# Two feed-forward units by plain products in place of one, and another order of weight casts, rests and sums around them

## The chip, the cores and the metric

The kernel runs on one core of one Trainium2 chip. The metric is the device time of one execution in microseconds (us), and the median of a few executions is compared.

## The reference, cut to what matters

One layer of a decoder step for 1,056 tokens (1,024 of a prompt and 32 sampled). The mixers ahead of the output projection stay as they are; the change sits in what follows:

```python
x = x + jnp.concatenate([conv_o, pool_o, nsa_o], axis=-1) @ w_out
gu = rmsnorm(x, g2) @ w_gu                                  # w_gu: 1024 x 5632, gate half and up half
return x + (jax.nn.silu(gu[..., :D_FF]) * gu[..., D_FF:]) @ w_down   # D_FF = 2816
```

After it comes a final RMSNorm. All of it is float32.

## The kernel before

**Exact products in three passes.** TensorE reads every float32 operand as a rounded high part (`...H`) and the rest that rounding leaves (`...L`). A product is high x high + high x low + low x high. ScalarE makes the high part of a weight block (a *cast*, `wHs`), VectorE the rest (`wLs`).

**Units.** The 2,816 hidden columns are cut into 22 units `F` of 128. A unit needs a gate and an up product: 128 output rows, 1,024 input rows (8 slices `k`), 1,056 tokens. Unit 0 is computed plainly: `first_gu` (gate, three chunks of 352 tokens in banks 0 to 2) and `first_up` (up, banks 3 to 5), each 8 x 3 x 3 = 72 matmuls of 352 columns. Units 1 to 21 (`gu_step`) use a seven-product scheme on a 2 x 2 split (gate/up rows by halves of the input rows by halves of the tokens): seven products `p` = 0 to 6, each 4 x 3 x 2 = 24 matmuls of 264 columns. It needs four sums of the tokens' halves (`tF[0..3]`, built by `combine`, cast to `tH`, rests `tL` by `rest_t`, order 1, 2, 0, 3), and for each unit four sums of weight blocks (`sum_w`). After every second unit comes a `dn_step` item: eight steps of the down projection, added to `yT`.

**Weights.** A ring of four slots holds *halves*, numbered through the program: half `h` is cast (`round_half`) once the matmuls on half `h`-4 are done, its rest follows (`rest_half`), and TensorE waits for that rest. `first_up` reads halves 0 to 3; unit 1 reads 4 to 17, two to a product.

**Order.** Every engine runs its queue in the order of the code. One list `FSTEPS` of steps (a product, or one step of the down projection) is walked by TensorE, ScalarE (casts, then `act_post`) and VectorE (`weights`, then `dve_post`). What unit 0 still needs of VectorE and ScalarE, and what the four sums need, is placed by hand between the first steps. GpSimd multiplies the up parts by the row's scale (`hid`, `parts`). Program PSUM pairs psA to psD (`pair`) are used in turn by job number. After the last step the last two units' down projection (`last_product`) runs with weights `lH`, `lL`, its results are added to `yT`, turned (`last_turn`) and stored.

Of the kernel before, what the change touches and what calls it, by code (L numbers as in the profile page):

```python
# [14 lines left out]
F32 = mybir.dt.float32  # L15
# [286 lines left out]

def ffn_steps():

    steps, half, job, part = [], 4, 0, 2 * KD + 3
    used = {h: ("third_mm", 2 * KD + h + 1) for h in range(3)}
    used[3] = ("unit_mm", WB + 2)
    for kind, F in ffn_items():
        for p in range(NPROD if kind == "u" else KD):
# [14 lines left out]
NJOBS = FSTEPS[-1][4][-1] + 1  # L324
STEP_OF = {j: t for t, x in enumerate(FSTEPS) for j in x[4]}
# [12 lines left out]
def raw_places():  # L338

    free, places, loads = [(k, 0) for k in (2, 3, 4, 0, 1)], {}, [16] * NRAW  # L340
    for kind, F in ffn_items():
        mine = FSTEPS[FIRST[kind, F]:FIRST[kind, F] + (NPROD if kind == "u" else KD)]
        last = [rest_count(x[3][-1]) for x in mine]
        names = ("A11", "A12", "A21", "A22", "X") if kind == "u" else range(4)
# [7 lines left out]
        for name, p in ((("A11", 2), ("A21", 3), ("X", 4), ("A12", 5), ("A22", 6)) if kind == "u" else  # L352
                        [(b, 2 * b + 1) for b in range(4)]):
            free.append((got[name], last[p]))
# [30 lines left out]
def build(nc, A, out):  # L385
    ctx = ExitStack()
    with ctx:
# [157 lines left out]
        tF = [at(f"tF{k}", [P, KH, TH], l)[:, :, :] for k, (_, l) in enumerate(T_AT)] + [at("tF3", [P, KH, TH], A_AT[1])[:, :, :]]  # L545
# [78 lines left out]

        def a_slot(F):

            return F % NASLOT if F < KF - 1 else NASLOT
# [5 lines left out]
        def job_pair(j):  # L633

            return (3 + j) % 4

        def raw_of(kind, F, p):

            if kind == "d":
                return RAWS[kind, F, p // 2]  # L640
            return RAWS[kind, F, ("A11", "A12", "A11", "A21", "X", "A12", "A22")[p]]

        def raw_half(kind, F, p, x):

            slot = raw_of(kind, F, p)[0]
            if kind == "d":
                return rawd[slot][:, :, P * (p % 2):P * (p % 2) + P]
            return rawg[slot][:, 2 * x:2 * x + 2, :]
# [3 lines left out]
        def _(sp):  # L652
# [184 lines left out]
            def load_block(kind, F, name, src):  # L837
# [8 lines left out]
                dst = (rawg if kind == "u" else rawd)[slot]  # L846
                sp.dma_start(dst[:, :, :], src).then_inc(s[f"load_in{slot}"], 16)

            for kind, F in ffn_items():
                if kind == "u":  # L850
# [25 lines left out]
        def _(pe):  # L876
# [445 lines left out]
            def first_up():  # L1322

                for k in range(KD):
                    h = k // 2
                    if k % 2 == 0:
                        pe.wait_ge(s["wL_done"], rest_count(h))
                    for wt, mv in ((wHs, gH), (wHs, gL), (wLs, gH)):
                        for n, (at, cw) in enumerate(chunks):
                            if k == 0 and wt is wHs and mv is gH:  # L1330
                                pe.wait_ge(s["out_ev"], 3 * (KD - 1) + n + 1)
                                pe.wait_ge(s["rest_ev"], 3 * (KD - 1) + n + 1)
                                if n == 2:
                                    pe.wait_ge(s["sd_done"], 3)
                            mm = pe.matmul(bank[3 + n][:, 0:cw], wt[:, h, k % 2, :], mv[:, k, at:at + cw],
                                           start=(k == 0 and wt is wHs and mv is gH), stop=(k == KD - 1 and wt is wLs))
                    if k == KD - 1:
                        mm.then_inc(s["unit_mm"], 1)
                    elif k % 2:
                        mm.then_inc(s["third_mm"], 1)  # L1340

            def job_free(j):

                if j == 0:
                    pe.wait_ge(s["sd_done"], 3)
                elif j == 1:
                    pe.wait_ge(s["t_done"], 2)
                elif j == 2:
                    pe.wait_ge(s["t_done"], 3)
                    pe.wait_ge(s["hid_done"], 1)  # L1350
                elif j == 3:
                    pe.wait_ge(s["hid_done"], 3)
                else:
# [3 lines left out]
                    elif p == 0:  # L1357
                        pe.wait_ge(s["act_part"], 3 + 3 * (F - 1) + 1)
                    else:
                        pe.wait_ge(s["u_sum"], 7 * (F - 1) + (None, 1, 2, 3, 5, 6, 7)[p])  # L1360

            def gu_step(F, p, halves, j):
# [4 lines left out]
                if F == 1 and p in (2, 3, 4, 6):  # L1367
# [12 lines left out]
            def dn_step(f, m, h, jobs):  # L1380

                if m == 0:
                    pe.wait_ge(s["aL_done"], 3 + 2 * (2 * f + 1))
# [14 lines left out]
            first_up()  # L1398
            for kind, F, p, halves, jobs in FSTEPS:
                if kind == "u":  # L1400
# [4 lines left out]
            def last_product(q):  # L1405
# [3 lines left out]
                if q == 0:  # L1409
                    pe.wait_ge(s["aL_done"], 3 + 2 * (KF - 1))  # L1410
# [43 lines left out]
        def _(sc_):  # L1454
# [295 lines left out]
            sc_.wait_ge(s["unit_mm"], WB + 1)  # L1750
            sc_.wait_ge(s["t_form"], 3)
            sc_.copy(tH[2], tF[2]).then_inc(s["t_gain"], 1)
            for n in range(3):
                sc_.wait_ge(s["t_done"], n + 1)
                sc_.activation(hid[:, n, :], hid[:, n, :], ACT.Silu).then_inc(s["act_part"], 1)
            sc_.copy(tH[0], tF[0]).then_inc(s["t_gain"], 1)

            def round_half(kind, F, p, x, h):

                if kind == "d":  # L1760
# [3 lines left out]
                elif x == 0:  # L1764
# [3 lines left out]
                    else:  # L1768
                        sc_.wait_ge(s["w_sum"], 4 * (F - 1) + {2: 3, 3: 2, 4: 1, 5: 4}[p])
# [4 lines left out]
            def round_a(F, th):  # L1774

                k = a_slot(F)
                sc_.wait_ge(s["hid_done"], 3 + 2 * (F - 1) + (2 - th))
# [3 lines left out]
                elif F == 1:  # L1781
                    sc_.wait_ge(s["t_form"], 8)
                sc_.copy(aHs[k][:, TH * th:TH * th + TH], parts[:, 3 if th else 2, :]).then_inc(s["aH_done"], 1)  # L1783

            def act_post(t):

                if t == -1:
                    for n, (at, cw) in enumerate(chunks):
                        sc_.wait_ge(s["hid_done"], n + 1)
                        sc_.copy(aHs[0][:, at:at + cw], hid[:, n, :]).then_inc(s["aH_done"], 1)  # L1790
# [3 lines left out]
                if kind == "u" and p == 0:  # L1794
                    if F == 1:
                        sc_.wait_ge(s["aL_done"], 3)
                    else:
                        sc_.wait_ge(s["hid_done"], 3 + 2 * (F - 2) + 1)
                    sc_.wait_ge(s["unit_mm"], job_count(jobs[0]))
                    sc_.copy(flat2(parts[:, 0, :]), pair[job_pair(jobs[0])]).then_inc(s["act_part"], 1)  # L1800
                elif kind == "u" and p in (2, 6):
                    sc_.wait_ge(s["t_done"], 3 + 2 * (F - 1) + (1 if p == 2 else 2))
# [50 lines left out]
        def _(dve):  # L1853
# [420 lines left out]
            for n, (c0, cw) in enumerate(chunks):  # L2274
                dve.tensor_tensor(hid[:, n, :], bank[n][:, 0:NCH], rstdB[:, c0:c0 + cw], ALU.mult).then_inc(s["t_done"], 1)
            combine(tF[3], lo, KH, tF[1])
            rest_t(1, KH + 1)
# [11 lines left out]
            def weights(kind, F, p, halves):  # L2289

                if kind == "u":
                    a11, a12, a21, a22, both = (rawg[RAWS[kind, F, n][0]] for n in ("A11", "A12", "A21", "A22", "X"))
                    done = 4 * (F - 1)
# [18 lines left out]
            def rest_a(F, th):  # L2312

                k, cols = a_slot(F), slice(TH * th, TH * th + TH)
                dve.wait_ge(s["aH_done"], 3 + 2 * (F - 1) + (2 - th))
# [3 lines left out]
            def hidden(F, th):  # L2319

                gate, up = parts[:, 0 if th else 1, :], parts[:, 3 if th else 2, :]
                dve.wait_ge(s["act_part"], 3 + 3 * (F - 1) + (3 if th else 2))
                dve.wait_ge(s["up_scaled"], 3 + 2 * (F - 1) + (2 - th))
                dve.tensor_tensor(up, gate, up, ALU.mult).then_inc(s["hid_done"], 1)  # L2324

            def dve_post(t):

                if t == -1:
                    dve.wait_ge(s["unit_mm"], WB + 2)
                    for n in range(3):  # L2330
                        dve.wait_ge(s["up_scaled"], n + 1)
                        dve.tensor_tensor(hid[:, n, :], bank[3 + n][:, 0:NCH], hid[:, n, :], ALU.mult).then_inc(s["hid_done"], 1)
                    for n, (c0, cw) in enumerate(chunks):
                        dve.wait_ge(s["aH_done"], n + 1)
                        dve.tensor_tensor(aLs[0][:, c0:c0 + cw], hid[:, n, :], aHs[0][:, c0:c0 + cw].bitcast(F32), ALU.subtract
                                          ).then_inc(s["aL_done"], 1)
                if t < 0:
                    return
# [7 lines left out]
                elif p:  # L2346
                    ps, done = pair[job_pair(jobs[0])], 7 * (F - 1)
# [12 lines left out]
                    if p == 1:  # L2360
                        dve.wait_ge(s["act_part"], 3 + 3 * (F - 1) + 1)
                        dve.wait_ge(s["hid_done"], 3 + 2 * (F - 1))
# [4 lines left out]
                    elif p == 3:  # L2367
                        dve.wait_ge(s["u_sum"], done + 2)
                        dve.wait_ge(s["aL_done"], 3 + 2 * (F - 1))
# [18 lines left out]
            for t, (kind, F, p, halves, jobs) in enumerate(FSTEPS):  # L2388
                weights(kind, F, p, halves)
                if t == 0:  # L2390
                    rest_t(2, KH + 2)
                dve_post(t - 2)
                if t == 2:
                    rest_t(0, KH + 3)
                if t == 3:
                    rest_t(3, KH + 4)
            for t in range(len(FSTEPS) - 2, len(FSTEPS)):
                dve_post(t)
            for h in range(2):
# [3 lines left out]
                                  ).then_inc(s["wL_done"], 1)  # L2403

# [49 lines left out]
        def _(pool):  # L2454
# [180 lines left out]
            for n, (c0, cw) in enumerate(chunks):  # L2635
                pool.wait_ge(s["act_part"], n + 1)
                pool.tensor_tensor(hid[:, n, :], hid[:, n, :], rstdB[:, c0:c0 + cw], ALU.mult).then_inc(s["up_scaled"], 1)
            for i in range(KF - 1):
                for q, th, count in ((3, 1, 4), (2, 0, 7)):
                    pool.wait_ge(s["u_sum"], 7 * i + count)  # L2640
# [50 lines left out]
```

## Time and profile before

| | |
|---|---|
| median of 3 runs | 1447.3 us (1445.84 to 1448.63) |
| the profiled execution | 1446.65 us |
| its span in the profile | 1444.8 us (1.85 us lie around it) |
| TensorE busy | 1384.1 us, 96% |
| VectorE, ScalarE, GpSimd busy | 1010.8, 578.3, 455.8 us |

The span is the time from the first to the last instruction. Busy times of the engines overlap. TensorE's matmuls are pipelined: one takes longer than the distance to the next, so paces are read from start to start.

### The profile page before, as it was taken

The page shows a single profiled execution, that of the slowest core. Times are in us where ns is not written, and L with a number is a line of the kernel's source. Part 1 is how long each engine was busy: PE and PEld are TensorE (multiplying, and loading weights), DVE is VectorE, ACT ScalarE, POOL GpSimd, SP SyncE. Part 2 cuts the span into 40 slices and gives each one's busy share as a digit, 9 for nine tenths or more (in the row PEclk, how much of TensorE's full clock was granted, in tenths as well). Part 3 has the DMA queues.
Part 4 walks back from the last instruction along what each step waited for, and adds up shares of the span by engine and source line. Part 5 has one row for each costly group of instructions (what it writes and reads, how often), then busy time and mean ns, then how long its engine had stood idle before and what let it go on. Part 6 is the DMA issues. An engine that isn't in the chain of part 4 may idle for free. (4 is left out here: it accounts for less than half of the span.)

```text
span 1444.8 us, 26021 instructions
## 1 busy us (share of the span) xinstructions
PE 1384.1 (96%) x10175; PEld 1312.9 (91%) x10175; DVE 1010.8 (70%) x1634; ACT 578.3 (40%) x1231; POOL 455.8 (32%) x432
## 2 busy tenths in 40 slices
PE   6999999898999999899989999999999999999996
PEld 5999998757888888799979999999999999999996
DVE  5589953316788888622697777786877777687866
ACT  5222124336777777532532323232332323232324
POOL 1103400477989889444310001010100001010114
PEclk9999999999999999999999999999999999999998
DMA  8831113944111010133111112121111112111213
GB/s 210 190 81 45 42 38 86 302 139 104 45 44 30 16 45 16 48 75 101 30 30 60 52 39 67 43 60 37 59 38 52 59 43 62 45 55 34 60 44 121
DMA packets 155626, 99.24 MB, mean 69 GB/s; under 512 B 35682, under 2 KB 150329, under 8 KB 155425
## 3 DMA queue, kind: packets, MB, share of 16 engines
q1 hardware_dynamic: 153009, 88.71, 22.1%
q0 software_dynamic: 2496, 8.88, 2.3%
q8 instruction: 81, 1.33, 0.4%
q14 instruction: 40, 0.33, 0.1%
HBM read 78.33 MB, written 13.19 MB: 63 GB/s over the span
## 5 line engine op out<-in xcount | busy, mean ns | idle before, releaser
L2641 POOL TENSOR_TENSOR parts<-parts,rstdB 128x528 f32<-128x528 f32 x42 | 64.0, 1524 | 588.3 <-DVE parts L2352 588.3
L1772 ACT CAST wHs<-rawg 128x256 fp32r<-128x256 f32 x294 | 119.1, 407 | 306.1 <-PE psD L1376 52.7
L2282 DVE TENSOR_TENSOR wLs<-rawg,wHs 128x256 fp32r<-128x256 f32 x294 | 126.1, 447 | 99.6 <-ACT wHs L1772 98.9
L2176 DVE TENSOR_TENSOR probL<-psC,probH 128x512 fp32r<-128x512 f32 x132 | 90.0, 688 | 35.3 <-ACT probH L1559 33.7
L2611 POOL TENSOR_SCALAR wide<-wide,small 128x128 f32<-128x128 f32 (+7 forms) x64 | 109.9, 1735 | 6.8 <-DVE small L2168 6.5
L1973 DVE SCALAR_TENSOR_TENSOR ybuf<-glu,convw,ybuf 128x1296 f32<-128x1296 f32 x60 | 103.1, 1762 | 0.7
L2611 POOL TENSOR_SCALAR narrow<-narrow,small 128x640 f32<-128x640 f32 (+4 forms) x64 | 93.9, 1485 | 20.2 <-DVE small L2168 20.2
L1559 ACT CAST probH<-psC 128x512 fp32r<-128x512 f32 x132 | 76.8, 585 | 33.6 <-PE psC L879 32.8
L2287 DVE TENSOR_TENSOR rawg<-rawg,rawg 128x512 f32<-128x512 f32 x84 | 70.0, 833 | 0.7
L1209 PE MATMUL psD<-probH,vS 128*128 128x512 f32 x132 | 63.2, 479 | 0.8 <-DVE probL L2176 0.8
L1772 ACT CAST wHs<-rawd 128x256 fp32r<-128x256 f32 x80 | 31.3, 402 | 68.4 <-PE psA L1393 21.3
L879 PE MATMUL psC<-cpk,narrow 128*128 128x128 f32 (+1 forms) x296 | 46.0, 276 | 6.9 <-DVE probL L2176 4.8
L1210 PE MATMUL psD<-probL,vS 128*128 128x512 f32 x132 | 52.2, 395 | 0.0
L2282 DVE TENSOR_TENSOR wLs<-rawd,wHs 128x256 fp32r<-128x256 f32 x80 | 52.0, 650 | 0.0
L879 PE MATMUL psC<-cpk,wide 128*128 128x128 f32 x320 | 48.3, 274 | 2.5 <-DVE probL L2176 2.5
L934 PE MATMUL psA<-xH,zH 128*128 128x352 f32 x144 | 47.5, 330 | 1.7 <-DVE zL L1942 1.7
L2127 DVE TENSOR_REDUCE nmax<-psA 128x1 f32<-128x640 f32 (+7 forms) x64 | 44.0, 693 | 5.7 <-PE psA L1186 3.9
L1783 ACT CAST aH<-parts 128x528 fp32r<-128x528 f32 x42 | 26.7, 635 | 53.0 <-DVE parts L2324 53.0
L2127 DVE TENSOR_REDUCE nmax<-psB 128x1 f32<-128x640 f32 (+7 forms) x64 | 45.1, 709 | 3.8 <-PE psB L1186 2.3
L879 PEld LDWEIGHTS psC<-cpk,narrow 128*128 128x128 f32 (+1 forms) x296 | 33.8, 140 | 15.0 <-DVE probL L2176 8.3
L934 PE MATMUL psA<-xH,zL 128*128 128x352 f32 x144 | 46.8, 325 | 0.0
L934 PE MATMUL psA<-xL,zH 128*128 128x352 f32 x144 | 46.6, 324 | 0.0
(516 smaller groups left out, 4720.8 us busy)
## 6 DMA issues: line engine op xcount, KB each, us to landing
rawg<-in_w_gu SPq DMA_DIRECT2D x84, 256.0 KB, 2.9
rawd<-in_w_down SPq DMA_DIRECT2D x40, 256.0 KB, 2.7
zraw<-in_w_in SPq DMA_DIRECT2D x12, 512.0 KB
xa<-in_x_prompt SPq DMA_DIRECT2D x8, 512.0 KB, 8.6
pages<-in_cache_cmp_kv SPq DMA_DIRECT2D x32, 128.0 KB, 2.4
qS<-qH SPq DMA_DIRECT2D x32, 128.0 KB, 2.4
qS<-qL SPq DMA_DIRECT2D x32, 128.0 KB, 2.4
xs<-in_x_prompt SPq DMA_DIRECT2D x8, 512.0 KB, 3.8
```

The costliest lines, as they stand in the source:

```text
L879: return pe.transpose(dst, src, ident[0:n, 0:n])
L934: mm = pe.matmul(bank[3 * (m % 2) + n][:, 0:w], wt[:, m % 2, k, :], mv[:, k, c0:c0 + w], start=(k == 0 and wt is zH and mv is xH), stop=(k ...
L1209: pe.matmul(bank[6 + g], vS[:, kt, vc:vc + P], probH[:, slot, :], start=first, stop=False)
L1559: op = sc_.copy(dst, srcfn(bank[turn_bank(u)]))
L1772: sc_.copy(wHs[:, h % NRING, :, :], raw_half(kind, F, p, x)).then_inc(s["wH_done"], 1)
L1973: op = dve.scalar_tensor_tensor(out=y, in0=x, scalar=w, in1=y, op0=ALU.mult, op1=ALU.add)
L2127: dve.tensor_reduce(nmax[:, job % 4:job % 4 + 1], p_scores(n, r)[:, 0:g_width(n)], AX, ALU.min).then_inc(s["score_in"], 1)
L2176: dve.tensor_tensor(probL[slot][:, :], bank[turn_bank(UNIT[key])], probH[:, slot, :].bitcast(F32), ALU.subtract).then_inc(s["pl_done"], 1)
L2282: dve.tensor_tensor(wLs[:, h % NRING, :, :], raw_half(kind, F, p, x), wHs[:, h % NRING, :, :].bitcast(F32), ALU.subtract).then_inc(s["wL_d ...
L2287: dve.tensor_tensor(out[:, :, :], a[:, :, :], b[:, :, :], op).then_inc(s["w_sum"], 1)
L2611: pool.tensor_scalar(p, p, precs[q % 4][:, r:r + 1], None, ALU.mult).then_inc(s["scaled"], 1)
L2641: pool.tensor_tensor(parts[:, q, :], parts[:, q, :], rstdB[:, TH * th:TH * th + TH], ALU.mult).then_inc(s["up_scaled"], 1)
```

## The change

The number of plain units goes from one to two (`NSTD` = 2). Unit 1 becomes a kind "s" of two steps: gate into banks 0 to 2, up into banks 3 to 5, each 72 matmuls of 352 columns through four halves of the ring (4 to 7 and 8 to 11). Its four weight blocks are used as loaded, without sums. The seven-product scheme starts with unit 2. Around these two steps the hand-placed work is put in another order, the fourth sum's place in memory moves to the third `aH` slot, and the pairs of PSUM banks are counted from the first seven-product step (`JU`). After the last step, each half of `lL` is written ahead of one of the last two steps' adds.

The diff, cut (in the parts left out the counters `3 + 2 * (F - 1)` become `DONE(F)`, and `F - 1` becomes `F - NSTD`). The units and TensorE:

```diff
-NPROD, NRING, NRAW, NASLOT = 7, 4, 5, 3
+NPROD, NRING, NRAW, NASLOT, NSTD = 7, 4, 5, 3, 2
...
-        items.append(("u", F))
+        items.append(("u" if F >= NSTD else "s", F))
...
-        tF = [at(f"tF{k}", [P, KH, TH], l)[:, :, :] for k, (_, l) in enumerate(T_AT)] + [at("tF3", [P, KH, TH], A_AT[1])[:, :, :]]
+        tF = [at(f"tF{k}", [P, KH, TH], l)[:, :, :] for k, (_, l) in enumerate(T_AT)] + [at("tF3", [P, KH, TH], A_AT[2])[:, :, :]]
...
-            return (3 + j) % 4
+            return (3 + j - JU) % 4
...
+            def plain(par, halves, free):
 
                 for k in range(KD):
-                    h = k // 2
+                    h = halves[k // 2]
                     if k % 2 == 0:
                         pe.wait_ge(s["wL_done"], rest_count(h))
...
             first_gu()
-            first_up()
+            plain(1, range(4), first_up).then_inc(s["unit_mm"], 1)
             for kind, F, p, halves, jobs in FSTEPS:
-                if kind == "u":
+                if kind == "s":
+                    done = "hid_done" if p else "t_done"
+                    plain(p, halves, lambda n: pe.wait_ge(s[done], 3 * (F - 1) + n + 1)).then_inc(s["unit_mm"], 1)
+                elif kind == "u":
                     gu_step(F, p, halves, jobs[0])
```

ScalarE's walk through the steps:

```diff
                 for x, h in enumerate(halves):
                     round_half(kind, F, p, x, h)
-                act_post(t - 2)
-                if t == 2:
-                    sc_.wait_ge(s["unit_mm"], WB + 2)
+                    if t == 0 and x == 1:
+                        plain_silu(0)
+                    elif t == 0 and x == 2:
+                        round_sum(2)
+                if t in (0, 3):
+                    plain_a(t // 3)
+                    if t == 0:
+                        round_sum(0)
+                elif t == 1:
+                    plain_silu(1)
+                elif t == 4:
+                    sc_.wait_ge(s["unit_mm"], WB + 4)
                     sc_.wait_ge(s["t_form"], 4)
                     sc_.copy(tH[3], tF[3]).then_inc(s["t_gain"], 1)
+                act_post(t - 2)
```

VectorE's, in `weights` and in its walk:

```diff
                 for x, h in enumerate(halves):
                     rest_half(kind, F, p, x, h)
+                    if kind == "s" and p and x < 2:
+                        rest_t(2 - 2 * x, KH + 2 + x)
+                    elif kind == "s" and p == 0 and x == 2:
+                        combine(tF[3], lo, KH, tF[1])
...
                 weights(kind, F, p, halves)
-                if t == 0:
-                    rest_t(2, KH + 2)
-                dve_post(t - 2)
-                if t == 2:
-                    rest_t(0, KH + 3)
-                if t == 3:
+                if t in (0, 3):
+                    plain_up(t // 3)
+                    if t == 0:
+                        rest_t(1, KH + 1)
+                elif t == 1:
+                    plain_gate(1)
+                if t >= 4:
+                    dve_post(t - 2)
+                if t == 5:
                     rest_t(3, KH + 4)
-            for t in range(len(FSTEPS) - 2, len(FSTEPS)):
-                dve_post(t)
             for h in range(2):
                 c = slice(512 * h, 512 * h + 512)
                 dve.wait_ge(s["wH_done"], LASTW + h + 1)
                 dve.tensor_tensor(lL[:, :, c], lraw[:, :, c], lH[:, :, c].bitcast(F32), ALU.subtract
                                   ).then_inc(s["wL_done"], 1)
+                dve_post(len(FSTEPS) - 2 + h)
```

`plain_gate`, `plain_up`, `plain_silu`, `plain_a` and `round_sum` are new names for work that stood written out in place: the gate parts by the scale into `hid`, the up products into `hid` and the rests `aL`, the Silu, the casts `aH`, and the cast of one sum.

**VectorE, from the end of unit 0's gate parts on.** The numbers behind the names are buffers: `rawg_160` to `rawg_164` the five weight blocks, `tF_154` to `tF_157` the sums 0 to 3. Before:

```order
L2255 SCALAR_TENSOR_TENSOR tF_157<-featT,small,tF_155 128x528 x4
L2264 TENSOR_TENSOR tL_152<-tF_155,tH_149 128x2112 [waits t_form,t_gain]
L2282 TENSOR_TENSOR wLs<-rawg_162,wHs 128x256 [waits wH_done] x2
L2287 TENSOR_TENSOR rawg_161<-rawg_164,rawg_160 128x512 [waits load_in0,load_in4]
L2287 TENSOR_TENSOR rawg_164<-rawg_164,rawg_162 128x512 [waits w_sum]
L2264 TENSOR_TENSOR tL_153<-tF_156,tH_150 128x2112 [waits t_form,t_gain]
L2282 TENSOR_TENSOR wLs<-rawg_163,wHs 128x256 [waits wH_done] x2
L2287 TENSOR_TENSOR rawg_162<-rawg_161,rawg_162 128x512 [waits w_sum]
L2332 TENSOR_TENSOR hid<-psB,hid 128x352 [waits up_scaled,unit_mm]
```

And of the change, the same place:

```order
L2337 TENSOR_TENSOR wLs<-rawg_162,wHs 128x256 [waits wH_done] x2
L2337 TENSOR_TENSOR wLs<-rawg_163,wHs 128x256 [waits wH_done]
L2294 SCALAR_TENSOR_TENSOR tF_157<-featT,small,tF_155 128x528 x4
L2337 TENSOR_TENSOR wLs<-rawg_163,wHs 128x256 [waits wH_done]
L2326 TENSOR_TENSOR hid<-psB,hid 128x352 [waits up_scaled,unit_mm]
L2326 TENSOR_TENSOR hid<-psC,hid 128x352 [waits up_scaled] x2
L2329 TENSOR_TENSOR aL_144<-hid,aH_140 128x352 [waits aH_done] x3
L2303 TENSOR_TENSOR tL_152<-tF_155,tH_149 128x2112 [waits t_form,t_gain]
L2337 TENSOR_TENSOR wLs<-rawg_164,wHs 128x256 [waits wH_done]
L2303 TENSOR_TENSOR tL_153<-tF_156,tH_150 128x2112 [waits t_form,t_gain]
L2337 TENSOR_TENSOR wLs<-rawg_164,wHs 128x256 [waits wH_done]
```

The first weight rests (`wLs`) of unit 1 stood behind the fourth sum and the rest of sum 1; now three of them stand ahead of the fourth sum, and the rests `tL` stand behind unit 0's `aL`, one at a time between weight rests.

**ScalarE, from the cast of the third sum on.** `rstdB` is the row's scale. Before:

```order
L1748 ACTIVATE rstdB<-psC,small 128x288 [waits moment_mm]
L1752 CAST tH_150<-tF_156 128x2112 [waits t_form,unit_mm]
L1755 ACT_TABLE_LOAD
L1755 ACTIVATE hid<-hid 128x352 [waits t_done] x3
L1756 CAST tH_148<-tF_154 128x2112
L1772 CAST wHs<-rawg_162 128x256 [waits third_mm,load_in2]
L1772 CAST wHs<-rawg_162 128x256 [waits third_mm]
```

Of the change:

```order
L1767 ACTIVATE rstdB<-psC,small 128x288 [waits moment_mm]
L1805 CAST wHs<-rawg_162 128x256 [waits third_mm,load_in2]
L1805 CAST wHs<-rawg_162 128x256 [waits third_mm]
L1773 ACT_TABLE_LOAD
L1773 ACTIVATE hid<-hid 128x352 [waits t_done] x3
L1805 CAST wHs<-rawg_163 128x256 [waits third_mm,load_in3]
L1785 CAST tH_150<-tF_156 128x2112 [waits t_form,unit_mm]
L1805 CAST wHs<-rawg_163 128x256 [waits unit_mm]
```

Two weight casts moved ahead of the Silu and its table load, and the casts of the sums behind weight casts.

**VectorE, the last steps of the down projection.** `featT` is the memory of `yT`. Before:

```order
L2345 TENSOR_TENSOR featT<-featT,psC 128x528 [waits y_add,unit_mm]
L2345 TENSOR_TENSOR featT<-featT,psD 128x528 [waits y_add,unit_mm]
L2345 TENSOR_TENSOR featT<-featT,psA 128x528 [waits y_add,unit_mm]
L2345 TENSOR_TENSOR featT<-featT,psB 128x528 [waits y_add,unit_mm]
L2402 TENSOR_TENSOR lL<-lraw,lH 128x2x512 [waits wH_done] x2
L2441 TENSOR_TENSOR featT<-featT,psA 128x384 [waits y_add,last_mm,gain2_in]
```

Of the change:

```order
L2451 TENSOR_TENSOR lL<-lraw,lH 128x2x512 [waits wH_done]
L2393 TENSOR_TENSOR featT<-featT,psD 128x528 [waits y_add,unit_mm]
L2393 TENSOR_TENSOR featT<-featT,psA 128x528 [waits y_add,unit_mm]
L2451 TENSOR_TENSOR lL<-lraw,lH 128x2x512 [waits wH_done]
L2393 TENSOR_TENSOR featT<-featT,psB 128x528 [waits y_add,unit_mm]
L2393 TENSOR_TENSOR featT<-featT,psC 128x528 [waits y_add,unit_mm]
L2491 TENSOR_TENSOR featT<-featT,psA 128x384 [waits y_add,last_mm,gain2_in]
```

The two `lL` moved from behind the last four adds to ahead of each two of them, and the pairs of these adds shifted by one.

## Rows read from the trace of the kernel before

**Rows 1.** The page: TensorE's busy time, share of the span, instructions; the others behind it.

```profile
PE 1384.1 (96%) x10175; PEld 1312.9 (91%) x10175; DVE 1010.8 (70%) x1634; ACT 578.3 (40%) x1231; POOL 455.8 (32%) x432
```

**Rows 2.** Windows: length, busy us of PE, PEld, DVE, ACT, POOL, granted clock, DMA.

```profile
724.70:752.00 27.30, 20.39 (x161) 19.88 (x162) 25.77 (x39) 9.42 (x20) 1.32 (x1) 1.00 0.14 39
752.00:780.00 28.00, 28.00 (x232) 28.00 (x232) 24.38 (x42) 11.17 (x26) 4.76 (x3) 1.00 0.19 58
```

**Rows 3.** Timeline of PE: start, length, instruction; in brackets idle time ahead and its releaser.

```profile
713.53 0.49 PE L1335 MATMUL psC<-gL,wHs 128*128 128x352 f32 x2
...
724.21 0.49 PE L1335 MATMUL psC<-gH,wLs 128*128 128x352 f32 x2
728.07 0.48 PE L1376 MATMUL psD<-gH,wHs 128*128 128x264 f32 x2 [3.37 <-DVE wLs L2282]
...
732.33 0.48 PE L1376 MATMUL psA<-gH,wHs 128*128 128x264 f32 x2 [1.11 <-DVE wLs L2282]
...
736.81 0.48 PE L1376 MATMUL psB<-tH,wHs 128*128 128x264 f32 x2 [1.31 <-DVE wLs L2282]
...
744.05 0.48 PE L1376 MATMUL psD<-tH,wHs 128*128 128x264 f32 x2 [1.12 <-DVE wLs L2282]
```

**Rows 4.** The chain that ended last, unit 2: start, length, piece.

```profile
753.08 2.92 PE psC L1376 x24
...
773.62 1.45 PE psB L1393 x12
```

**Rows 5.** Timeline of DVE around unit 1.

```profile
720.28 4.85 DVE L2255 SCALAR_TENSOR_TENSOR tF<-featT,small,tF 128x528 f32<-128x528 f32 x4
725.23 2.36 DVE L2264 TENSOR_TENSOR tL<-tF,tH 128x2112 fp32r<-128x2112 f32 x1
...
732.44 0.68 DVE L2287 TENSOR_TENSOR rawg<-rawg,rawg 128x512 f32<-128x512 f32 x1
733.04 0.51 DVE L2332 TENSOR_TENSOR hid<-psB,hid 128x352 f32<-128x352 f32 x1
...
736.25 0.75 DVE L2282 TENSOR_TENSOR wLs<-rawg,wHs 128x256 fp32r<-128x256 f32 x2
...
739.18 0.75 DVE L2282 TENSOR_TENSOR wLs<-rawg,wHs 128x256 fp32r<-128x256 f32 x2
```

**Rows 6.** Timeline of POOL, and of DVE at the two earlier groups of the sums.

```profile
720.17 3.71 POOL L2637 TENSOR_TENSOR hid<-hid,rstdB 128x352 f32<-128x352 f32 x3 [16.46 <-ACT hid L1755]
...
705.41 5.65 DVE L2255 SCALAR_TENSOR_TENSOR tF<-featT,small,tF 128x528 f32<-128x528 f32 x8
```

**Rows 7.** Timeline of ACT in unit 1.

```profile
724.73 0.41 ACT L1772 CAST wHs<-rawg 128x256 fp32r<-128x256 f32 x1 [1.07 <-PE psC L1335]
733.59 1.35 ACT L1790 CAST aH<-hid 128x352 fp32r<-128x352 f32 x3 [8.45 <-DVE hid L2332]
...
736.25 1.96 ACT L1816 CAST gH<-tF 128x2112 fp32r<-128x2112 f32 x1
738.11 1.02 ACT L1772 CAST wHs<-rawg 128x256 fp32r<-128x256 f32 x3
```

**Rows 8.** The chain that ended last, from the end of the last step on.

```profile
1397.02 1.98 issue
1398.99 3.89 PE psA L1420 x12
1402.88 1.06 PE psB L1420 x6
```

**Rows 9.** Timelines of DVE and ACT at the same place.

```profile
1391.22 0.70 DVE L2345 TENSOR_TENSOR featT<-featT,psB 128x528 f32<-128x528 f32 x1 [0.74 <-PE psB L1393]
...
1397.05 0.70 DVE L2345 TENSOR_TENSOR featT<-featT,psB 128x528 f32<-128x528 f32 x1 [0.74 <-PE psB L1393]
1397.67 2.35 DVE L2402 TENSOR_TENSOR lL<-lraw,lH 128x1024 fp32r<-128x1024 f32 x2
...
1385.70 2.00 ACT L1822 CAST lH<-lraw 128x1024 fp32r<-128x1024 f32 x2
```

**Rows 10.** Windows of PE: length, busy us, granted clock, DMA share, GB/s.

```profile
725.00:728.00 3.00, 0.00 (x0) 1.00 0.00 0
...
1399.00:1401.00 2.00, 2.00 (x6) 0.50 0.00 0
1403.00:1405.00 2.00, 2.00 (x15) 1.00 0.02 4
```

More of the change, by code:

```diff
@@ L308, in ffn_steps @@
     for kind, F in ffn_items():
-        for p in range(NPROD if kind == "u" else KD):
-            if kind == "u":
+        for p in range({"u": NPROD, "s": 2, "d": KD}[kind]):
+            if kind == "s":
+                mine, jobs = tuple(range(half, half + 4)), (job,)
+                for h in mine[:-1]:
+                    part += 1
+                    used[h] = ("third_mm", part)
+            elif kind == "u":
                 part += 1
@@ L351, in raw_places @@
             places[kind, F, name] = (slot, after, loads[slot])
-        for name, p in ((("A11", 2), ("A21", 3), ("X", 4), ("A12", 5), ("A22", 6)) if kind == "u" else
-                        [(b, 2 * b + 1) for b in range(4)]):
+        for name, p in {"u": (("A11", 2), ("A21", 3), ("X", 4), ("A12", 5), ("A22", 6)),
+                        "s": (("A11", 0), ("A12", 0), ("A21", 1), ("A22", 1)),
+                        "d": [(b, 2 * b + 1) for b in range(4)]}[kind]:
             free.append((got[name], last[p]))
@@ L1749, in _, with plain_silu, plain_a, round_sum @@
                                scale=CONV_W / D).then_inc(s["sd_done"], 1)
[L1750 to L1756, printed above, removed]
-            def round_half(kind, F, p, x, h):
-                if kind == "d":
+            def plain_silu(F):
+                for n in range(3):
+                    sc_.wait_ge(s["t_done"], 3 * F + n + 1)
+                    sc_.activation(hid[:, n, :], hid[:, n, :], ACT.Silu).then_inc(s["act_part"], 1)
+            def plain_a(F):
+                for n, (at, cw) in enumerate(chunks):
+                    sc_.wait_ge(s["hid_done"], 3 * F + n + 1)
+                    sc_.copy(aHs[F][:, at:at + cw], hid[:, n, :]).then_inc(s["aH_done"], 1)
+            def round_sum(k):
+                sc_.wait_ge(s["unit_mm"], WB + 1)
+                sc_.wait_ge(s["t_form"], 3)
+                sc_.copy(tH[k], tF[k]).then_inc(s["t_gain"], 1)
+            def round_half(kind, F, p, x, h):
+                if kind == "s":
+                    if x % 2 == 0:
+                        slot, _, count = raw_of(kind, F, p, x)
+                        sc_.wait_ge(s[f"load_in{slot}"], count)
+                elif kind == "d":
                     if p % 2 == 0:
@@ L2321, in hidden @@
                 gate, up = parts[:, 0 if th else 1, :], parts[:, 3 if th else 2, :]
-                dve.wait_ge(s["act_part"], 3 + 3 * (F - 1) + (3 if th else 2))
-                dve.wait_ge(s["up_scaled"], 3 + 2 * (F - 1) + (2 - th))
+                dve.wait_ge(s["act_part"], 3 * F + (3 if th else 2))
+                dve.wait_ge(s["up_scaled"], DONE(F) + (2 - th))
                 dve.tensor_tensor(up, gate, up, ALU.mult).then_inc(s["hid_done"], 1)
             def dve_post(t):
[L2328 to L2338, printed above, removed]
                 kind, F, p, _, jobs = FSTEPS[t]
@@ L2346, in dve_post @@
                 elif p:
-                    ps, done = pair[job_pair(jobs[0])], 7 * (F - 1)
+                    ps, done = pair[job_pair(jobs[0])], 7 * (F - NSTD)
                     a, b, c, d = (parts[:, q, :] for q in range(4))
@@ L2633, in _ @@
             pool.wait_ge(s["inv_done"], 3)
[L2635 to L2638, printed above, removed]
+            for F in range(NSTD):
+                for n, (c0, cw) in enumerate(chunks):
+                    pool.wait_ge(s["act_part"], 3 * F + n + 1)
+                    pool.tensor_tensor(hid[:, n, :], hid[:, n, :], rstdB[:, c0:c0 + cw], ALU.mult).then_inc(s["up_scaled"], 1)
+            for F in range(NSTD, KF):
                 for q, th, count in ((3, 1, 4), (2, 0, 7)):
-                    pool.wait_ge(s["u_sum"], 7 * i + count)
+                    pool.wait_ge(s["u_sum"], 7 * (F - NSTD) + count)
                     pool.tensor_tensor(parts[:, q, :], parts[:, q, :], rstdB[:, TH * th:TH * th + TH], ALU.mult
```

116 lines of the change are left out of this document (65 added, 51 removed).

## The prediction

> **What bounds the kernel now.** I read the page first: TensorE is busy for 96% of the span [rows 1], so a change must save TensorE's time or its waits. The windows by stage come next. From the second unit of seven products on TensorE is full (28.00 of 28.00 us), but in the 27.30 us from the end of unit 0 it works for only 20.39, and there VectorE is the full one, with 25.77 [rows 2]. The third view is TensorE's timeline, for what ended its idle times: four waits in unit 1, of 3.37, 1.11, 1.31 and 1.12 us, all released by a weight rest of VectorE [rows 3]. The last view is the chain that ended last, which shows one more gap of 1.98 us between the last step and the last down projection, put down to "issue" [rows 8].
>
> What unit 1 loses is best read from starts. The up product of unit 0 runs 66 matmuls from 713.53 to 724.21 us, 0.162 each, so 11.65 for 72; its last matmul starts at 724.37 and another could start at 724.53. Unit 2 starts at 753.08 and, with no wait, takes 20.54 until 773.62 [rows 3, 4]. Unit 1 has the same 168 matmuls and took 753.08 - 724.53 = 28.55, so 8.0 us are lost: 6.9 of waits, and the filling and draining of the array at four restarts.
>
> **The price of the second plain unit.** It replaces 168 matmuls of 264 columns by 144 of 352. The up product of unit 0 is that very form in the same loop: 2 x 11.65 = 23.30 us against 20.54, a cost of 2.76. If nothing waits, unit 2 starts at 724.53 + 23.30 = 747.83 instead of 753.08, **5.25 us earlier**.
>
> **Whether the two products wait.** Each takes its four halves 2.91 us apart: 724.53, 727.44, 730.35, 733.27, then 736.18, 739.09, 742.0, 744.9. VectorE is done with the gate parts at 720.28, where the fourth sum starts now [rows 5]. With the new order the rests of halves 4 and 5 come there, by 721.1 (two in 0.75). Half 6 is cast when the up product's third quarter is done (721.7, cast 0.41), its rest runs at 722.2. Here GpSimd comes in. The sum's instructions take 4.85/4 = 1.21 us beside GpSimd's three multiplies, and 5.65/8 = 0.71 without [rows 5, 6]. I let the rest lose a whole multiply (3.71/3 = 1.24), and let the sum take 4.85 again: it ends at 728.7, half 7's rest at 729.1, needed at 733.27. Then come three up multiplies and three `aL` (2.6: from the weight sum at 732.44 to the rest at 736.25 are 3.81, without idle time, and they hold these six and two weight sums of 0.6), one rest of a sum (2.36) and half 8's rest (0.4): 734.5, needed at 736.18. Half 9 follows one `tL` later (737.2, needed 739.1), halves 10 and 11 by 740.3 (needed 742.0). So the closest margin is 1.7 us, at pessimistic prices; I take no wait. ScalarE's casts ahead of these are not later: `aH` 1.35 and one cast of a sum (1.96) [rows 7] end before VectorE gets to half 8. Moving casts 4 and 5 ahead of the Silu makes the Silu wait for the second quarter of the up product (718.8) and for its table load; GpSimd's multiplies then end a good microsecond later, still ahead of the up multiplies at 729.
>
> **What comes late next.** Sums, casts and rests that unit 1 waited for are now needed by unit 2 (from 747.83, a product each 2.93). Two places are close:
> - Its third product, needed at 753.70. Half 15's cast waits for the up product's end; as the same cast before started 0.36 after the last matmul's start (724.73 after 724.37), it is at 748.05. Cast 0.41, rest 0.4, then a weight sum at 748.85. From such a sum over the same six instructions and another sum to the next weight rest it took those 3.81 [rows 5], and TensorE's release is half a microsecond behind: 753.2, half a microsecond early.
> - Its fifth, needed at 759.57. The casts `aH` start 0.55 after the first up multiply (733.59 after 733.04), so at 750.0 here; ScalarE then needs 4.5 from there to half 18 (733.59 to 738.11, the same casts, copy and cast of the fourth sum in another order [rows 7]), so the rest of half 18 starts at 754.9 at the latest. From that rest over two adds and the rest of the fourth sum to TensorE's release it took 739.18 to 744.05, 4.87: 759.8. **A wait of 0.2 us**, between nothing and 1.1 (what stood there before [rows 3]).
>
> After that VectorE has only the usual work of a unit, which hid completely before [rows 2]. What falls away in unit 1 (four weight sums of 0.6, seven adds, six casts) lay on VectorE and ScalarE and is part of the waits already counted. SP still loads four blocks for unit 1; the next unit's first block loses its wait, the others follow rests at 729 and 740 and are used 14 us later or more. The fourth sum's new place holds back only the first `aH` of unit 2, well behind that sum's rest. Price: nothing. So unit 1 gives 5.25 - 0.2 = **5.05**.
>
> **The end.** TensorE's last step ends at 1397.02 and the next product waits for the first half of `lL`, which VectorE writes from 1397.67, half of 2.35, so until 1398.85; TensorE starts at 1398.99 [rows 8, 9]. The view says "issue", but this delay of 0.14 is what lies between a rest and a matmul elsewhere too, and nothing else in its wait list is late. `lH` is ready by 1387.7. In the changed order the first `lL` starts behind the add of 1391.22, at 1391.9, and ends at 1393.1; the second lies between the next two pairs of adds, in idle time of 0.7 to 0.8 us an add. The pairs' rotation frees the first product's banks one add earlier. So the 1.97 us gap closes. More is to be had: after the gap the granted clock is 0.50, the 1.2 GHz level, and the first 12 matmuls take 3.89 us; six take 1.06 at the other level [rows 8, 10], so 12 would take 2.12, and 1.77 more are saved if the level holds. From there on TensorE sets the pace and VectorE follows it, so all of it reaches the end: 1402.88 becomes 1399.14, **3.74 us**. With the gap closed there is no idle time ahead of these matmuls that could have brought the level down, and I take the whole. Lower bound 1.97, if the level falls all the same.
>
> The Trainium skill (TensorE: Matmul & The Clock Gate, "Part 1: The HAM clock gate") ties the level to how busy the engine has recently been and says that the moment of the change varies from run to run. The trace agrees at 1399, but not at 725 to 728, where 3.4 us without a matmul left the level at 1.00 [rows 3, 10]. By that rule the forecast's end keeps the full level; that one gap tells and a longer one doesn't is why I keep the case below.
>
> **Sum.** 5.05 + 3.74 = 8.8 us off the profiled execution's 1446.65: 1437.9. The median of the runs is 0.65 above it, which would give 1438.5. I say 1438.2, 0.6% faster.
>
> **Rivals.**
> - *The level falls anyway* in the last down projection: 1.8 us given back, 1440.0. For it: the gap at 725 shows that idle time alone doesn't explain the level. Against: nothing else marks 1399. 0.14.
> - *Unit 2 inherits waits.* The two close places, or later products behind them, cost 1 to 4 us: 1439.2 to 1442.2. For it: margins of half a microsecond there, each drawn from rows of another order. Against: VectorE was behind in unit 1 by a fourth sum and three rests `tL` that are now done 8 us before. 0.14.
> - *The change doesn't do what it says*: waits of 8 us come back in the plain products or unit 2, as GpSimd's multiplies and in-order casts hold VectorE up. Then the 2.76 are paid on top, the end's 3.74 hide them, and the time is 1447.3 - 1.0 = 1446.3. 0.06.
> - *Slower: the plain products run at the lower level.* The 12 matmuls above cost 0.324 each where 0.177 is the pace, a factor of 1.83; on 23.3 us that is 19 us more, 1457. It decides from six tenths of them on (8.8 + 2.9 = 11.7 us given back). Against: the level was 1.00 there with four waits [rows 2], now there are none. 0.04.
>
> **How the numbers follow.** The forecast has 0.62, from 1436.9 (no wait at all, from the fastest of the runs shown, 1445.84) to 1439.0 (from their median, with another half microsecond of waits). The range reaches over the next two to 1441.8. 0.2%, or 2.9 us, is about what a measurement of this kernel can tell from no change: faster 0.90, same 0.06, slower 0.04.
>
> **What would show it.** Right: no idle time of TensorE from 713 to the end of unit 2, two groups of 72 matmuls in 23.3 us, unit 2 starting 23.3 us after the up product; a wait of at most a few tenths at its fifth product; the first `lL` more than 3 us ahead of its reader, no gap and a clock of 1.00 there. Wrong: a wait released by VectorE in the plain products or at unit 2's third or fifth, or 0.50 in the last down projection.

## The result and the profile after

The changed kernel takes 1439.55 us (median of 8 executions, 1437.02 to 1442.22) against 1447.97 of the kernel before in the same sessions: a ratio of 0.9934 with a 95% interval of 0.9923 to 0.9945, 0.66% faster (by the two medians alone it is 8.4 us, 0.58%). Its profiled execution took 1438.98 us with a span of 1437.1, 7.7 less than before. The work ahead of the feed-forward part varies between executions by a few microseconds, so parts are compared from a common start, the first gate product of unit 0, which lies between 698.3 and 703.3 us in the ten profiles of this document. It starts at 698.6 us before and at 699.7 after; from there to the end it is 746.2 and 737.4, **8.8 us less**.

TensorE's waits between 698 and 790 us (who waited for whom, total, times, longest), of the change:

```profile
PE psC L1352 <- ACT rstdB L1767: 0.7, 1, 0.7
```

And of the list before, the line of the same wait:

```profile
PE psC L1335 <- ACT rstdB L1748: 0.7, 1, 0.7
```

The four waits of unit 1 for VectorE's weight rests [rows 3] are gone; the one wait left, in unit 0's up product, was there before too. The windows over the two plain products, over unit 2 and over the first two products of the last down projection, with the columns of [rows 2] (length, busy us of PE, PEld, DVE, ACT, POOL, clock, DMA):

```profile
725.60:749.10 23.50, 23.50 (x148) 23.50 (x147) 17.84 (x26) 7.52 (x15) 2.93 (x3) 1.00 0.12 34
749.10:769.60 20.50, 20.50 (x170) 20.50 (x170) 16.65 (x30) 10.09 (x21) 1.32 (x1) 1.00 0.21 66
1393.00:1395.00 2.00, 2.00 (x14) 2.00 (x13) 1.26 (x2) 0.23 (x1) 0.00 (x0) 1.00 0.00 0
```

TensorE is full in all three and at the 2.4 GHz level; VectorE, busy for 25.77 of 27.30 us in [rows 2], now has a quarter of its time free in the plain products and a fifth in unit 2. The chain that ended last (start, length, piece), to set beside [rows 4] and [rows 8]:

```profile
749.08 2.93 PE psD L1392 x24
752.01 2.94 PE psA L1392 x24
...
760.80 2.96 PE psD L1392 x24
...
769.64 1.45 PE psC L1409 x12
...
1391.59 1.45 PE psC L1409 x12
1393.04 2.10 PE psA L1439 x12
1395.14 1.05 PE psB L1439 x6
```

Unit 0's up product, counted from its wait for ScalarE, began at 713.13 before and 714.21 after (timeline of PE, before and after, and the first matmul of the plain products):

```profile
713.13 0.40 PE L1335 MATMUL psC<-gH,wHs 128*128 128x352 f32 x1 [0.68 <-ACT rstdB L1748]
```

```profile
714.21 0.40 PE L1352 MATMUL psC<-gH,wHs 128*128 128x352 f32 x1 [0.66 <-ACT rstdB L1767]
...
725.61 0.49 PE L1352 MATMUL psA<-gH,wHs 128*128 128x352 f32 x2
```

Unit 2 starts 39.95 us behind that before (753.08) and 34.87 after (749.08): 5.08 less. From the end of unit 2 to the end of the last step nothing moved: 1397.02 - 773.62 = 623.40 and 1393.04 - 769.64 = 623.40. From there the last down projection's third product starts 5.86 us later before and 2.10 after: 3.76 less. Both together are the 8.8.

VectorE's timeline shows how close it was (start, length, instruction):

```profile
723.39 1.08 DVE L2337 TENSOR_TENSOR wLs<-rawg,wHs 128x256 fp32r<-128x256 f32 x1 [1.29 <-ACT wHs L1805]
724.40 3.50 DVE L2294 SCALAR_TENSOR_TENSOR tF<-featT,small,tF 128x528 f32<-128x528 f32 x4
727.82 0.41 DVE L2337 TENSOR_TENSOR wLs<-rawg,wHs 128x256 fp32r<-128x256 f32 x1
...
753.70 0.75 DVE L2337 TENSOR_TENSOR wLs<-rawg,wHs 128x256 fp32r<-128x256 f32 x2
755.71 0.76 DVE L2337 TENSOR_TENSOR wLs<-rawg,wHs 128x256 fp32r<-128x256 f32 x2 [1.25 <-ACT wHs L1805]
...
760.02 0.76 DVE L2337 TENSOR_TENSOR wLs<-rawg,wHs 128x256 fp32r<-128x256 f32 x2
...
1387.86 1.22 DVE L2451 TENSOR_TENSOR lL<-lraw,lH 128x1024 fp32r<-128x1024 f32 x1
```

The first rest of a pair takes 0.43 and TensorE follows 0.14 behind, so the rest at 753.70 lets unit 2's third product go at 754.27, needed at 754.95, and the one at 760.02 lets the fifth go at 760.59, needed at 760.80. The first half of `lL` is done 4 us ahead of its reader.

### The profile page after: what moved, and what is told of

Read it like the earlier page. It is cut to its first block, busy times and chain, and to the rows that moved or that the text cites. A ratio compares the mean times of both kernels' runs of the same rounds, so it can differ in the third digit from the quotient of the medians.

```text
span 1437.1 us, 25945 instructions
## 1 busy us (share of the span) xinstructions
PE 1386.6 (96%) x10151; PEld 1317.1 (92%) x10151; DVE 1000.8 (70%) x1620; ACT 575.6 (40%) x1226; POOL 454.3 (32%) x433
## 4 chain that ended last, share of the span: by engine, by line
PE 78%; DVE 9%; ACT 5%; SPq 3%; issue 3%; DMA 2%; POOL 0%; DVEq 0%; POOLq 0%; ACTq 0%
PE psD L1392 7%; PE psC L1392 7%; PE psA L1392 7%; PE psB L1392 7%; PE psC L892 4%; DVE ybuf L2012 4%; PE psA L1409 4%; PE psB L1409 4%; PE psD L1409 4%; PE psC L1409 4%; PE psA L1288 2%; DMA zraw<-in_w_in 2%; PE psA L947 2%; PE psB L1288 2%; PE psC L1288 2%
## 5 line engine op out<-in xcount | busy, mean ns | idle before, releaser
L2692 POOL TENSOR_TENSOR parts<-parts,rstdB 128x528 f32<-128x528 f32 x40 | 61.0, 1524 | 568.3 <-DVE parts L2400 568.3
L2342 DVE TENSOR_TENSOR rawg<-rawg,rawg 128x512 f32<-128x512 f32 x80 | 66.2, 828 | 0.7
```

## The experiments

**The order of `lL` alone**, on the kernel before:

```diff
-            for t in range(len(FSTEPS) - 2, len(FSTEPS)):
-                dve_post(t)
             for h in range(2):
...
                                   ).then_inc(s["wL_done"], 1)
+                dve_post(len(FSTEPS) - 2 + h)
```

> The kernel before with one part of the change alone: each half of lL ahead of one of the last two steps' adds. My theory: the gap of 1.97 us ahead of the last down projection is VectorE's lL and nothing else, and the 0.50 of the granted clock behind it follows from the gap; so the gap closes, the first 12 matmuls take 2.1 us at clock 1.00 and the kernel is 3.7 us faster than before (ratio 0.9974), unit 1 unchanged with its four waits. Rival, the level falls there whatever stands ahead: 0.50 stays for the first matmuls and only 2.0 us are gained (0.9986). Rival, the gap is 'issue' as the view says: it stays, 0 us.

Measured: ratio 0.9978 (0.9961 to 0.9995). Its chain at the end:

```profile
1395.44 1.45 PE psB L1393 x12
1396.89 2.10 PE psA L1420 x12
```

No gap, and the 12 matmuls take 2.10: this part alone carries the end's gain. From the first gate product on the span is 742.4, 3.8 less than before. The wait put down to "issue" was VectorE's `lL`. In unit 1 the waits at the first and the fifth product stand (3.38 and 1.14 us), but here the clock did fall in the first one; the second product's wait of 1.1 is gone and the third's is 0.2. Two windows of PE (length, busy us, clock, DMA share, GB/s):

```profile
728.00:729.00 1.00, 1.00 (x5) 0.50 0.00 0
...
734.00:737.00 3.00, 2.78 (x24) 1.00 0.00 0
```

It cost nothing: unit 2 starts at 752.95, 39.96 us behind 712.99, as before (39.95). The slower products only ate up the waits behind them, since VectorE set the pace.

**The second plain unit alone**: the changed kernel with the lines above put back.

> The changed kernel with lL behind the last four adds, as before. My theory: the gap of about 2.0 us returns ahead of the last down projection and with it the lower level for the first 12 matmuls, 3.7 us slower than the changed kernel and 5.1 us faster than before (ratio 0.9965). Rival, the pairs' shift alone takes the gap away: no loss against the changed kernel (0.9939). Rival, the gap returns but the level holds: 2.0 us of loss (0.9953).

Measured: ratio 0.9960 (0.9945 to 0.9975); span from the first gate product 739.6, 6.6 less than before. Its chain at the end:

```profile
1390.18 1.45 PE psC L1409 x12
1391.62 1.98 issue
1393.60 2.35 PE psA L1439 x12
1395.95 1.05 PE psB L1439 x6
```

The gap is back to the hundredth, so the pairs' shift had no part in its closing. But the 12 matmuls take 2.35, of which 0.25 is the restart, and the granted clock is 1.00 throughout: here the level held, as the second rival said, and not as my theory did. The same gap cost 2.2 us in this execution and 3.76 in the one of [rows 8]; the interval of the ratio covers both. The two parts' ratios multiply to 0.9938, which is the whole change within the intervals.

**The sums first again**, in the changed kernel:

```diff
             plain_gate(0)
+            combine(tF[3], lo, KH, tF[1])
+            rest_t(1, KH + 1)
...
-                    elif kind == "s" and p == 0 and x == 2:
-                        combine(tF[3], lo, KH, tF[1])
...
-                    if t == 0:
-                        rest_t(1, KH + 1)
```

> The changed kernel with the fourth sum and the rest of the first sum back ahead of unit 1's first weight rests on VectorE (the old order), everything else as changed. My theory: the rest of half 4 ends behind 4.9 + 2.4 us of sums, and the first plain product waits 3.3 to 3.7 us for it, once; the later halves are then in time, so the kernel is 3.4 to 3.8 us slower than the changed one (ratio to before about 0.9965). Rival, the plain products' long quarters hide the order: no wait, 0.9939. Rival, the wait also brings the clock down to 0.50 for some of the product: 5 us or more slower.

Measured: ratio 0.9981 (0.9965 to 0.9997), and 742.2 us from the first gate product, 4.8 more than the changed kernel. The timeline of PE at the wait:

```profile
732.49 0.95 PE L1352 MATMUL psA<-gH,wHs 128*128 128x352 f32 x2 [3.18 <-DVE wLs L2339]
```

And a window of PE behind it (length, busy us, clock, DMA share, GB/s):

```profile
733.00:734.00 1.00, 1.00 (x5) 0.50 0.00 0
```

And the start of unit 2, from the chain:

```profile
757.55 2.93 PE psD L1392 x24
```

One wait of 3.2 us, where my theory had it, but it brought the clock down, as the rival said, and here TensorE sets the pace, so the restart and the slower matmuls (together about 1.7 us) count too; the 4.8 lie between the theory's 3.8 and the rival's 5. Unit 2 starts 39.79 us behind the up product's start (717.76), 0.16 less than before (39.95). Most of what the second plain unit brings hangs on the order: without it the end's 3.8 us are nearly all that is left.

**The order alone, with unit 1 in seven products**, on the kernel before:

```diff
-            combine(tF[3], lo, KH, tF[1])
-            rest_t(1, KH + 1)
...
-                if t == 0:
-                    rest_t(2, KH + 2)
-                dve_post(t - 2)
-                if t == 2:
-                    rest_t(0, KH + 3)
-                if t == 3:
-                    rest_t(3, KH + 4)
+                if t == 1:
+                    combine(tF[3], lo, KH, tF[1])
+                    rest_t(1, KH + 1)
+                elif t == 2:
+                    rest_t(2, KH + 2)
+                elif t == 3:
+                    rest_t(0, KH + 3)
+                dve_post(t - 2)
+                if t == 4:
+                    rest_t(3, KH + 4)
...
-            sc_.copy(tH[0], tF[0]).then_inc(s["t_gain"], 1)
...
                     round_half(kind, F, p, x, h)
+                if t == 1:
+                    sc_.copy(tH[0], tF[0]).then_inc(s["t_gain"], 1)
                 act_post(t - 2)
```

> The kernel before with unit 1 in seven products, but with its first weight rests ahead of the fourth sum, the sums' rests spread over the next steps, and ScalarE's cast of sum 0 behind the first four weight casts. My theory: VectorE is full there for 25.8 of 27.3 us and its work stays the same, so the first wait of 3.4 us goes and comes back at the third to sixth product; unit 2 starts within 1.5 us of where it started before (ratio 0.999 to 1.001). Rival, the order was the fault and not the amount of work: the first wait goes for good, 3 us or more faster (0.998 or below), and the second plain unit was not needed.

Measured: ratio 0.9987 (0.9972 to 1.0002). Its list of TensorE's waits in units 1 and 2:

```profile
PE psB L1376 <- DVE wLs L2281: 4.5, 1, 4.5
```

And the chain at that place:

```profile
739.34 5.54 PE psB L1376 x24
744.88 2.92 PE psC L1376 x24
...
756.59 2.92 PE psC L1376 x24
```

The first wait went and came back at the third product, as one of 4.5 us, with the lower level behind it (5.54 for a product that takes 2.94). Unit 2 starts 39.18 us behind the up product's start (717.41) against 39.95: 0.8 gained of 8.0. The lower level is not what kept the rest: VectorE's rests for the fifth and sixth products came at

```profile
746.02 0.75 DVE L2281 TENSOR_TENSOR wLs<-rawg,wHs 128x256 fp32r<-128x256 f32 x2
...
749.57 0.75 DVE L2281 TENSOR_TENSOR wLs<-rawg,wHs 128x256 fp32r<-128x256 f32 x2
```

and let TensorE go no earlier than 746.59 and 750.14, so by my estimate from these rows unit 2 would have started some 0.6 us earlier at the full level. This order is one of several possible, but in it too VectorE had only 1.1 us of idle time from the gate parts to unit 2's start, so in this order the work is the bound. That no order does better is not shown, and the interval of the ratio reaches the rival's 0.998.

**A shorter gap**: the changed kernel with the first half of `lL` between the last step's two adds.

```diff
...
+                        if th == 0:
+                            between()
...
-                dve_post(len(FSTEPS) - 2 + h)
+
+            dve_post(len(FSTEPS) - 2)
+            dve_post(len(FSTEPS) - 1, lambda: last_rest(0))
+            last_rest(1)
```

`last_rest(h)` writes half `h` of `lL`, and `between` is what is run between a step's two adds.

> The changed kernel with the first half of lL between the last step's two adds instead of ahead of the last four. My theory: TensorE waits for its rest about 0.5 us instead of 2.0 at the last down projection, and nothing else moves; after so short a gap I expect the granted clock to stay at 1.00, so 0.5 to 0.7 us are lost in the profile against the changed kernel. Rival, any gap there brings the level down: 0.50 behind it, 2 us or more lost.

Measured: one execution of 1439.79 us; 738.2 from the first gate product, 0.8 more than the changed kernel, just above what I expected: the gap of 0.5 and 0.25 of restart (12 matmuls in 2.35). The level held in this execution.

**The square roots first**, a version of the changed kernel:

```diff
-            sc_.wait_ge(s["t_form"], 2)
-            sc_.wait_ge(s["wL_done"], rest_count(3))
-            sc_.copy(tH[1], tF[1]).then_inc(s["t_gain"], 1)
             for n, (at, cw) in enumerate(tchunks):
                 sc_.wait_ge(s["moment_mm"], n + 1)
...
+            sc_.wait_ge(s["t_form"], 2)
+            sc_.wait_ge(s["wL_done"], rest_count(3))
+            sc_.copy(tH[1], tF[1]).then_inc(s["t_gain"], 1)
```

> The changed kernel with ScalarE's cast of sum 1 behind the three square roots of the row scales instead of ahead of them. My theory: the one wait left around the units, 0.66 us of unit 0's up product for ScalarE, goes, VectorE's reciprocals start a microsecond earlier, and nothing else waits, so the profile from the first gate product on is 0.8 to 0.9 us shorter than the changed kernel's. Rival, VectorE or a later cast takes the time back: no gain, with a wait in a plain product instead.

Measured: one execution of 1438.25 us; 736.4 from the first gate product, 1.0 less than the changed kernel, and no wait of TensorE is left between 690 and 800 us.

**The finished tiles' scaling spread out**, on top of it (the two `tensor_scalar` of the first tiles behind the sixth and seventh turned tiles instead of both behind the fifth):

```diff
...
                     if key[0] == "y" and key[1] and key[2] == 4:
                         last_inverse(key[1] - 1)
-                        if key[1] == 1:
-                            last_scale(0)
+                    if key[:2] == ("y", 1) and key[2] in (5, 6):
+                        last_scale(0, slice(key[2] - 5, key[2] - 4))
```

> The run with the square roots first, and besides VectorE's scaling of the first two finished token tiles one at a time behind the next two turned tiles instead of both in a row. My theory: both waits of 0.5 us of TensorE for VectorE in the last down projection get smaller, some 0.6 us on top of the 0.8 to 0.9, so 1.4 us less than the changed kernel, ratio to before about 0.9925. Rival, the scaled tiles' stores leave later and the end is set by them: no more than the 0.8 to 0.9 (0.993).

Measured: ratio 0.9926 (0.9911 to 0.9942), median 1438.77; 736.0 from the first gate product, 1.4 less than the changed kernel, 0.4 less than with the square roots first, and one of the two waits of half a microsecond for VectorE in the last down projection is gone. It is the fastest version by the profile; by time it cannot be told from the changed kernel, as the intervals overlap.

**The kernel before, profiled again**, without an edit.

> The kernel before, unchanged, profiled once more. My theory after the runs so far: the five waits are the same to 0.1 us, but which of them the lower level of the clock follows is not fixed: in the first profile it followed the gap of 2.0 us at the last down projection and not the one of 3.4 in unit 1, in the run with the lL order alone it followed the 3.4. So the first 12 matmuls of the last down projection take anything from 2.1 to 3.9 us. Rival, the level follows each place as in the first profile: 1.00 in unit 1, 0.50 and 3.9 us at the end.

Measured: one execution of 1446.43 us, 746.1 from the first gate product. The chain at the end:

```profile
1396.87 1.98 issue
1398.85 3.20 PE psA L1420 x12
1402.05 1.73 PE psB L1420 x6
```

And windows of PE, in unit 1 and behind the last gap:

```profile
728.00:730.00 2.00, 2.00 (x9) 0.50 0.00 0
...
1398.90:1400.00 1.10, 1.10 (x7) 1.00 0.00 0
1400.00:1401.00 1.00, 1.00 (x5) 0.50 0.00 0
```

The waits of unit 1's first, third and fifth products are as in the first profile (3.38, 1.28 and 1.13 us), but the clock fell in the first one, the slower product behind it ate up the second's wait, and of the five waits that I expected again this one is gone. Unit 2 starts 39.94 us behind the up product's start, as before. At the end the clock fell only a microsecond behind the gap. 3.20 + 1.73 for 18 matmuls is 1.78 over the 3.15 that they take after the change (2.10 + 1.05), nearly the loss of [rows 8] (3.89 + 1.06, 1.80), a little later.

## Why the prediction was right

- **The forecast** was 1438.2 us against a measured 1439.55, and 8.8 us off against 8.4 between the medians and 8.8 in the profile. Both stretches moved by what the sum had: 5.08 for 5.05, 3.76 for 3.74, and 0.00 between them. That the first agrees to 0.03 is luck: the plain products were 0.17 dearer than priced, and the wait of 0.2 that I took off did not come. The time itself lies half a microsecond above the band that I gave to the forecast (1436.9 to 1439.0) and among the times of the rival with waits in unit 2; the number alone would have pointed to that rival, and only the profile, which shows no such wait, decides. The kernel before was slower in these sessions too, 1447.97 against the 1447.3 that I counted from.
- **The price of a plain unit.** The two products took 23.47 us, from 725.61, the place that I had at 724.53 (the up product began 1.08 later in this execution), to 749.08, instead of 23.30; unit 2 then took 20.56 for 20.54. That the plain form could be priced from unit 0's own loop was right.
- **No wait in the plain products.** Right, with more room than I gave. I let the fourth sum take 4.85 again; it took 3.50. Beside GpSimd the third rest took 1.08 (I allowed 1.24 more than its 0.4), and GpSimd's three multiplies took 2.95, not 3.71.
- **The close places.** The third product was 0.7 us early (I had 0.5). The fifth, where I put a wait of 0.2, had none and was 0.2 early: counted from unit 2's start, the rest of half 18 came 0.4 earlier than I had it. The casts `aH` began 0.2 earlier, and ScalarE needed 4.22 from them to half 18 (751.05 to 755.27), not the 4.5 read in the other order, where one copy had waited (timeline of ACT, below). From that rest to TensorE's release it took 4.88, for 4.87 in the rows.

```profile
751.05 1.35 ACT L1779 CAST aH<-hid 128x352 fp32r<-128x352 f32 x3 [1.53 <-DVE hid L2326]
...
755.27 0.71 ACT L1805 CAST wHs<-rawg 128x256 fp32r<-128x256 f32 x2
```

- **The gap at the end** was `lL`, as the run with the order of `lL` alone shows, not an instruction's issue.
- **The clock's share.** I counted all of the 1.77 us behind that gap as saved. In the profiled pair that is what happened, but of four profiles with this gap three lost 1.78 to 1.80 with the restart (the two of before, and the run of the order in seven products, 3.43 + 1.52 for 18 matmuls) and one only the restart's 0.25. The gap of 1.98 therefore costs 2.2 or 3.8 us by execution, and that the first profile was one of the dearer ones, so that 3.76 met 3.74, was in part luck. What I argued for the rival, that the level does not follow idle time alone, is real; the rival itself, a fall without a gap, showed in none of the five profiles without one (12 matmuls in 2.10 each time). Whether the clock accounts for the difference between 8.8 and 8.4 is open: both lie within the interval of the ratio, 8.0 to 11.1 us.
- **The rivals.** Unit 2 inherited no wait. Waits did come back where the order was undone: 3.2 us in the plain product. Up to unit 2's start the second plain unit in the old order gained 0.16 us in its profile, the order tried with unit 1 in seven products 0.8, and both together 5.08, so the gain needs both. The slower rival's mechanism, the plain product at the lower level, did appear in the run with the old order, and cost with the restart about 1.7 us behind a wait of 3.2; it did not in the changed kernel, which has no wait.

## What to carry to other kernels

A scheme that saves multiplications can cost more than it saves in the first rounds, where its sums are still being made: price the plain form from a neighbour that runs it, and the waits from start to start, which here gave 8.0 us where the listed waits add up to 6.9. Place weight preparation ahead of everything that is needed later, and the last weights of a phase ahead of the bookkeeping of the phase before. A gap of the engine that bounds costs its length, a restart and perhaps a slower clock; where that engine waits for another one all the same, the slower clock is paid out of the waits behind it and costs nothing more (unit 1 before: 39.95 us without the fall, 39.96 with it).

## What the runs showed of the hardware

- The clock's fall behind a gap is not fixed. Over 3.4 us without a matmul in unit 1 it stayed at 1.00 in the first profile of the kernel before and fell to 0.50 in the second and in the run with the `lL` order alone. Behind 1.98 us at the end it fell at once (first profile), a microsecond later (second profile) or not at all (the second plain unit alone). The Trainium skill (TensorE: Matmul & The Clock Gate, "Part 1: The HAM clock gate") says that the moment of the change varies from run to run; it has figures for the rise, and these runs show it for the fall.
- A restart after a wait cost about 0.25 us beyond the wait at the full level (12 matmuls in 2.35 instead of 2.10), after 0.5 us as after 2.0. Four of these come to 1.0 of the 1.1 us that the prediction put down to four restarts in unit 1.
- VectorE's and GpSimd's instructions were slower side by side: GpSimd's three multiplies took 3.71 us beside four of VectorE's sums and 2.95 in the changed order, where less of VectorE's work fell on them (below, timeline of POOL), and the four sums 4.85 and 3.50. With GpSimd idle beside them four sums took 2.80 (the order alone in seven products).

```profile
722.35 2.95 POOL L2688 TENSOR_TENSOR hid<-hid,rstdB 128x352 f32<-128x352 f32 x3 [17.54 <-ACT hid L1773]
```
